# Gather and scatter columns of the next expert pair inside the present pair, down matrices in halves, final norm by token tile

## The edit

On TensorE the gather of pair n+1 is cut in two: the first half stands between the up product and the transposes of pair n, the second between those transposes and the down product. The transposes of the spread matrix of pair n+1 stand before the scatter of pair n. VectorE makes the selection two pairs on, and scales the gathered tokens of pair n+1 ahead of the eviction of pair n's down product. ScalarE makes the scatter columns after the scatter of the pair before. Each down matrix is fetched in two transfers of 1 MB, and the down product waits for the first halves before its first step and for the second halves before its third. The scatter counts each token tile by itself; the final norm and the stores go tile by tile (and half by half for the stores), with the Sqrt table asked for ahead of the squares.

```diff
@@ -553,10 +554,13 @@
                             left(True, k * EARLY + j)
                         sp.dma_start(pair_slot(j)[:, k * DC // 2:(k + 1) * DC // 2, :],
                                      up_half_source(w, L, e, k)).then_inc(up_in[k][j], 16)
-                for e in range(2):
-                    left(False, 2 + e)
-                    sp.dma_start(down_slot(4 + e),
-                                 w2[L, 2 * i + e].rearrange("(p c) n -> p c n", p=P)).then_inc(down_in[e], 16)
+                for k in range(2):
+                    for e in range(2):
+                        if k == 0:
+                            left(False, 2 + e)
+                        sp.dma_start(down_slot(4 + e)[:, 2 * k:2 * k + 2, :],
+                                     w2[L, 2 * i + e].rearrange("(p c) n -> p c n", p=P)[:, 2 * k:2 * k + 2, :]
+                                     ).then_inc(down_in[k][e], 16)
                 sp.reg_add(m, m, 1)
 
             for L in range(LAYERS):
...
@@ -596,9 +600,11 @@
                 sp.nop()
             for s in range(TT):
 
-                sp.wait_ge(fin_out, s + 1)
-                sp.dma_start(out[0, s * P:(s + 1) * P, :], uN[:, s, :]).then_inc(out_done, 16)
-            sp.wait_ge(out_done, 16 * TT)
+                for half in range(HALVES):
+                    cols = slice(half * SLAB, (half + 1) * SLAB)
+                    sp.wait_ge(fin_out, HALVES * s + half + 1)
+                    sp.dma_start(out[0, s * P:(s + 1) * P, cols], uN[:, s, cols]).then_inc(out_done, 16)
+            sp.wait_ge(out_done, 16 * TT * HALVES)
 
 
         @block.gpsimd
...
@@ -978,13 +984,23 @@
 
                 act.wait_ge(*due(rank_ready, 1))
                 passes = act.value_load(npass_i[0:1, 0:1], min_val=1, max_val=MAX_PASSES)
-                def pair():
-                    n = act.snap(u)
+                def scatter_columns(n):
 
                     act.wait_ge(gt_done, n + 1)
                     act.activation(scat[:, 0, :], ps[:, 2, 0:T], ACT.Copy, scale=cst[:, C_MLO:C_MLO + 1])
                     act.activation(scat[:, 1, :], ps[:, 2, 0:T], ACT.Copy,
                                    scale=cst[:, C_MHI:C_MHI + 1]).then_inc(scat_ready, 1)
+
+                def next_scatter_columns():
+
+                    n = act.snap(u)
+                    for s in range(TT):
+                        act.wait_ge(added[s], n)
+                    scatter_columns(n)
+
+                def hidden():
+                    n = act.snap(u)
+
                     act.wait_ge(up_done, n + 1)
                     act.activation(up_sb.rearrange("t (c p) -> t p c", c=FC), ps[:, 1, :].rearrange("t (p c) -> t p c", c=FC),
                                    ACT.Copy).then_inc(up_out, 1)
...
@@ -995,26 +1011,30 @@
 
 
 
-                pair()
+                scatter_columns(act.snap(u))
+                hidden()
                 act.wait_ge(*due(ups_used, 2))
                 for j in range(2):
                     act.wait_ge(ahead_in[1][j], L * 16 + 16)
                     act.activation(pair_slot(j)[:, DC // 2:DC, :], ahead_buf[1][j], ACT.Copy).then_inc(up_in[1][j], 16)
                 with act.Fori(1, PAIRS) as _i:
-                    pair()
+                    next_scatter_columns()
+                    hidden()
                 with act.If(passes > 1):
                     with act.Fori(1, passes) as _p:
                         with act.Fori(0, PAIRS) as _i:
-                            pair()
+                            next_scatter_columns()
+                            hidden()
                     act.nop()
                 act.nop()
 
-            act.wait_ge(added, act.snap(u))
+            act.activation(spare, cst[:, C_ID:C_ID + 1], ACT.Sqrt)
             for s in range(TT):
+                act.wait_ge(added[s], act.snap(u))
                 act.activation(uT[:, s * FC:(s + 1) * FC, :].rearrange("p c t -> p (c t)"), h_sum(s), ACT.Square,
                                accum_out=ss[:, s:s + 1]).then_inc(fin_ss, 1)
-            act.wait_ge(fin_var, 1)
-            act.activation(ss, ss, ACT.Sqrt).then_inc(fin_sq, 1)
+                act.wait_ge(fin_var, s + 1)
+                act.activation(ss[:, s:s + 1], ss[:, s:s + 1], ACT.Sqrt).then_inc(fin_sq, 1)
 
 
         @block.vector
...
@@ -1469,38 +1489,54 @@
 
                 def pair_select(n, i):
 
+                    if n is not None:
+                        dve.wait_ge(xg_done, n)
+                        dve.wait_ge(spread_ready, n * 2)
                     dve.tensor_tensor(sel, two(rank, i).unsqueeze(3).to_broadcast([P, TT, 2, CAP]),
                                       iota.unsqueeze(1).unsqueeze(1).to_broadcast([P, TT, 2, CAP]),
                                       ALU.is_equal).then_inc(sel_ready, 1)
-                def pair_spread(n, i):
+                def pair_spread(n, i, again=True):
 
                     dve.wait_ge(sel_ready, n + 1)
+                    if again:
+                        dve.wait_ge(gt_done, n)
                     for dup in range(2):
                         dve.tensor_tensor(spread[:, :, :, dup, :], sel,
                                           two(tok_w, i).unsqueeze(3).to_broadcast([P, TT, 2, CAP]),
                                           ALU.mult).then_inc(spread_ready, 1)
 
-                def pair_tail(n):
+                def pair_tokens(n):
 
                     dve.wait_ge(xg_done, n + 1)
                     dve.tensor_tensor(xe, ps[:, 0, :].rearrange("p (c s) -> p c s", c=DC),
                                       expert_gain.unsqueeze(2).to_broadcast([P, DC, 2 * CAP]),
                                       ALU.mult).then_inc(xe_ready, 1)
 
+                def pair_tail(n, more=True):
+
                     dve.wait_ge(silu_ready, n + 1)
                     a4 = ps[:, 2, :].rearrange("p (f e w s) -> p f e w s", f=FC, e=2, w=2)
                     dve.tensor_tensor(up_t, silu_t, a4[:, :, :, 1, :], ALU.mult).then_inc(upt_ready, 1)
+                    if more:
+                        pair_tokens(n + 1)
                     dve.wait_ge(y_done, n + 1)
                     dve.tensor_copy(y_sb, ps[:, 3, :]).then_inc(y_out, 1)
                     dve.reg_add(u, u, 1)
 
-                pair_select(dve.snap(u), 0)
+                def pair_two_on(i):
+
+                    n = dve.snap(u)
+                    pair_tail(n)
+                    pair_select(n + 2, i + 2)
+                    pair_spread(n + 2, i + 2)
+
+                pair_select(None, 0)
                 ch.link(dve.tensor_tensor(tok_w, oh1, over(w_1, EXPERTS), ALU.mult))
                 ch.link(dve.tensor_tensor(tok_w2, oh2, over(w_2, EXPERTS), ALU.mult))
                 ch.link(dve.tensor_tensor(tok_w, tok_w, tok_w2, ALU.add))
                 dve.wait_ge(*due(full[bank("counts")], turn("counts")))
                 ch.link(dve.tensor_reduce(cnt1, ps[:, bank("counts"), 0:EXPERTS], AX.X, ALU.max))
-                pair_spread(dve.snap(u), 0)
+                pair_spread(dve.snap(u), 0, again=False)
                 ch.link(dve.tensor_scalar(cnt1, cnt1, float(D), None, ALU.mult))
                 ch.link(dve.tensor_tensor(thr7, cst[:, C_THR:C_THR + MAX_PASSES - 1],
                                           cnt1.to_broadcast([P, MAX_PASSES - 1]), ALU.is_lt))
...
@@ -1509,37 +1545,45 @@
                 dve.wait_ge(*due(rank_ready, 1))
                 dve.sem_inc(np_ready, 1)
 
-                pair_tail(dve.snap(u))
-                with dve.Fori(1, PAIRS) as i:
-                    n = dve.snap(u)
+                def pair_ahead(n, i):
+
                     pair_select(n, i)
                     pair_spread(n, i)
-                    pair_tail(n)
+
+                pair_tokens(dve.snap(u))
+                pair_ahead(dve.snap(u) + 1, 1)
+                with dve.Fori(0, PAIRS - 2) as i:
+                    pair_two_on(i)
+                pair_tail(dve.snap(u))
+                pair_tail(dve.snap(u), more=False)
                 passes = dve.value_load(npass_i[0:1, 0:1], min_val=1, max_val=MAX_PASSES)
                 with dve.If(passes > 1):
                     with dve.Fori(1, passes) as _p:
                         dve.drain()
                         dve.tensor_scalar(rank, rank, -float(CAP), None, ALU.add)
                         dve.drain()
-                        with dve.Fori(0, PAIRS) as i:
-                            n = dve.snap(u)
-                            pair_select(n, i)
-                            pair_spread(n, i)
-                            pair_tail(n)
+                        pair_ahead(dve.snap(u), 0)
+                        pair_tokens(dve.snap(u))
+                        pair_ahead(dve.snap(u) + 1, 1)
+                        with dve.Fori(0, PAIRS - 2) as i:
+                            pair_two_on(i)
+                        pair_tail(dve.snap(u))
+                        pair_tail(dve.snap(u), more=False)
                     dve.nop()
                 dve.nop()
 
```

(77 more changed lines are left out.)

## What the kernel has to compute

```python
# u = rmsnorm(h, norm_ffn_g[i]); expert, weights = two best of 32 for each token
def expert_block(args):
    xb, e = args
    hdn = jax.nn.silu(xb @ w1[e]) * (xb @ w3[e])      # w1, w3: 1024 x 512, w2: 512 x 1024, float32
    return hdn @ w2[e]
...
out = jnp.einsum('nkd,nk->nd', y, weights.astype(y.dtype))
h = h + out.reshape(B, S, D)
...
return rmsnorm(h, final_norm_g)
```

## The kernel as it stood

| | before |
|---|---|
| time, median of 3 runs | 1791.09 us (1790.96 to 1793.93) |
| the profiled execution: its time, its span | 1792.14 us, 1790.3 us |
| TensorE busy | 1501.6 us (84%) |
| VectorE, ScalarE busy | 618.4 us, 524.7 us |
| moved by DMA | 532.94 MB, mean 298 GB/s |
| gather matmuls (L1946) | 117.9 us busy, 1024 of them (32 a pair) |
| down matmuls (L1993) | 181.0 us busy, 119.7 us idle before them, of it 114.9 us until a DMA landed |
| scatter matmuls (L2003) | 118.4 us busy |

### Its profile

How to read it: one execution, slowest core, us unless ns; L and a number is a source line. 1 busy time by engine, 2 the same in 40 slices (tenths; PEclk the granted TensorE clock), 3 DMA queues, 4 the chain that set the end, 5 groups by cost and what they waited for, 6 DMA issues and landing times.

```text
span 1790.3 us, 24014 instructions
## 1 busy us (share of the span) xinstructions
PE 1501.6 (84%) x9680; PEld 1013.8 (57%) x9680; DVE 618.4 (35%) x1012; ACT 524.7 (29%) x819; POOL 58.0 (3%) x102
## 2 busy tenths in 40 slices
PE   5999999999877676767699999999987767676765
PEld 5778889897323232323277978998843323232322
DVE  4657786654000010101054668775520101010101
ACT  4535555553110100000153465635431000000001
POOL 3011000000000000000000200000000000000000
PEclk9999999999998888898999999999989989888988
DMA  8535335754899999999955452357469999999995
GB/s 267 196 118 183 123 141 178 259 223 188 340 425 423 425 423 425 423 425 424 421 192 176 124 193 103 142 193 277 182 262 396 424 425 424 424 424 424 425 423 246
DMA packets 108943, 532.94 MB, mean 298 GB/s; under 512 B 7784, under 2 KB 7976, under 8 KB 67654
## 3 DMA queue, kind: packets, MB, share of 16 engines
q1 hardware_dynamic: 105440, 524.12, 73.4%
q0 software_dynamic: 3424, 7.83, 1.8%
q10 hardware_dynamic: 12, 0.05, 0.0%
HBM read 525.68 MB, written 2.10 MB: 295 GB/s over the span
## 4 chain that ended last, share of the span: by engine, by line
PE 56%; DMA 37%; DVE 3%; ACT 2%; issue 1%; SPq 1%; PEldq 0%; DVEq 0%; ACTq 0%
DMA ring<-in_w_dram 36%; PE ps L1993 10%; PE ps L1612 7%; PE ps L1617 6%; PE ps L1613 6%; PE ps L1646 5%; PE ps L1647 5%; PE ps L1652 5%; PE ps L1962 2%; PE ps L1694 2%; DMA ring<-in_w_xkv_dram 1%; PE ps L1751 1%; PE ps L2003 1%; PE ps L1774 1%; PE ps L1946 1%
## 5 line engine op out<-in xcount | busy, mean ns | idle before, releaser
L1099 DVE TENSOR_TENSOR weight_split<-ring,weight_split 128x1024 fp32r<-128x1024 f32 x224 | 270.5, 1222 | 166.6 <-ACT weight_split L717 163.9
L717 ACT ACTIVATE weight_split<-ring 128x1024 fp32r<-128x1024 f32 x224 | 234.0, 1058 | 227.6 <-PE ps L1652 89.3
L1962 PE MATMUL ps<-ring,big 128*32 128x512 f32 x2048 | 238.7, 608 | 63.3 <-DMA ring<-in_w_dram 35.9
L1993 PE MATMUL ps<-ring,big 128*32 128x512 f32 x1024 | 181.0, 872 | 119.7 <-DMA ring<-in_w_dram 114.9
L1612 PE MATMUL ps<-operand_split,weight_split 128*128 128x256 f32 x896 | 228.3, 292 | 4.8 <-ACT weight_split L717 3.2
L1613 PE MATMUL ps<-operand_split,weight_split 128*128 128x256 f32 x896 | 220.0, 283 | 0.0
L1962 PEld LDWEIGHTS ps<-ring,big 128*32 128x32 f32 x2048 | 74.0, 111 | 206.5 <-issue 206.4
L1612 PEld LDWEIGHTS ps<-operand_split,weight_split 128*128 128x128 f32 x896 | 171.6, 192 | 18.2 <-issue 13.1
L1993 PEld LDWEIGHTS ps<-ring,big 128*32 128x32 f32 x1024 | 46.0, 152 | 231.9 <-issue 226.1
L1613 PEld LDWEIGHTS ps<-operand_split,weight_split 128*128 128x128 f32 x896 | 171.9, 192 | 2.3 <-issue 2.2
L985 ACT ACTIVATE big<-ps,cst 128x256 f32<-128x256 f32 x32 | 15.1, 473 | 524.8 <-PE ps L1951 524.8
(11 more groups left out here) (243 smaller groups left out, 1506.4 us busy)
## 6 DMA issues: line engine op xcount, KB each, us to landing
ring<-in_w_dram SPq DMA_DIRECT2D x248, 1024.0 KB, 17.6
ring<-in_w_dram SPq DMA_DIRECT2D x64, 2048.0 KB, 19.3
ring<-in_w_in_dram SPq DMA_DIRECT2D x28, 2048.0 KB, 8.4
ring<-in_w_xkv_dram SPq DMA_DIRECT2D x8, 2048.0 KB, 7.9
ring<-in_w_attn_out_dram SPq DMA_DIRECT2D x4, 2048.0 KB, 7.7
ring<-in_w_conv_out_dram SPq DMA_DIRECT2D x4, 2048.0 KB, 8.0
ring<-in_w_out_dram SPq DMA_DIRECT2D x4, 2048.0 KB, 7.8
big<-in_w_dram SPq DMA_DIRECT2D x8, 1024.0 KB, 12.9
```

What stands on the lines that cost most here:

```text
L717: act.activation(split_quarter(k, 0), landed_quarter(k), ACT.Copy).then_inc(w_hi, 1)
L1099: dve.tensor_tensor(split_quarter(k, 1), landed_quarter(k), split_quarter(k, 0).bitcast(F32), ALU.subtract).then_inc(w_lo, 1)
L1962: last = pe.matmul(ps[CAP * j:CAP * (j + 1), 1, :], xe[:, k, e * CAP:(e + 1) * CAP], pair_slot(j)[:, k, :], start=(k == 0), stop=(k == DC ...
L1993: last = pe.matmul(ps[CAP * j:CAP * (j + 1), 3, :], up_t[:, f, e, :], w[:, f, half * SLAB:(half + 1) * SLAB], start=(f == 0), stop=(f == F ...
```

## Timing with the edit

About level: a run takes 0.3% less time than it did.

The changed kernel takes 1786.25 us (median of 15 runs, 1783.12 to 1792.83) against 1792.97 us for the kernel before in the same rounds (1790.08 to 1795.43). The ratio is 0.997, 95% interval 0.9962 to 0.9979: faster by 3.8 to 6.8 us, where 8.3 us had been forecast. The two profiled executions are 7.0 us apart (spans 1790.3 and 1783.3 us).

A forecast was written before the change was run, and what follows sets the result against it. The transfer queue, not TensorE, was taken to set the pace in both expert stages. Heads 5 + end 5.8 + layer 0's end 1.5 - halves 4 = 8.3 us faster, giving 1782.8 us, range 1777 to 1787 us.

The forecast's parts named there:

- Steady pairs buy nothing: Steady expert pairs: moving the next pair's gather, 3.5 to 3.7 us a pair, into TensorE's waits gains nothing.
- The halved down matrices slow the queue: Down transfers of the expert pairs: four halves cost 0.13 us a pair more, +4 us over some 30 pairs.
- Head of the stage: Start of each layer's expert stage: earlier issue closes a queue gap, 2.5 us a layer, 5 us for two.
- Tail: End of the kernel: half the down product, squares, table load, normalising and a shorter store save 5.8 us.
- what layer 0 hands on: Passage to layer 1: layer 0's head gain and end saving, less its slower queue, counted as kept, +2.0 us in all.
- The 1.5 us at layer 0's end: End of layer 0: half the down product saved, counted as 1.5 us because the next layer's first slab lands later.

## Afterwards

### Why the forecast had the direction and the places right and the gain too large

- **Steady pairs buy nothing: right.** It was said that the transfer queue paces the expert pairs, so that moving 3.6 us of gather a pair into TensorE's waits gains nothing there. Over 16 pairs a layer the pair period did not fall at all. The moved work only joined two waits on the queue into one of 6.30 us.
- **The halved down matrices slow the queue: right in kind and size.** Forecast 0.13 us a pair and 4 us in all; measured 0.15 us a pair (29.82 for 29.67 us) and 1.9 and 2.2 us in the two layers, from the third pair on. With halves the period was 29.82 us with the overlap and without it; with whole matrices it was 29.67 us with the overlap and without it. So the cut into halves is the cause and the order on TensorE is not: packets of 8 KB take 313.6 ns, those of 16 KB 614.8 ns. The Trainium skill, "DMA: Bandwidth & Descriptors", section "Bandwidth", asks for transfers of 1 MiB or more for at least 75% of the peak. The trace agrees, with 422 GB/s in pieces of 1 MB, and shows that the step to 2 MB is still worth 0.5%.
- **Head of the stage: 2.5 us a layer forecast, 3.3 and 3.0 us measured.** The gap in the queue closed as described: the up transfers that used to be issued at 474.72 us went out at 468.77 us, before the down transfers issued at 460.53 us (9.9 us of traffic) were through. The term was too small because it charged 1.0 us for a delay of those down transfers by the second gather half, and there was none: they were issued at 461.43 us before. So the up transfers went out 5.3 us earlier (5.95 us, less the 0.6 us by which the stage began earlier), where 3.6 us had been counted. The gain is the overlap's: with the overlap and whole down matrices the head of layer 0 won 3.75 us, with the halves and without the overlap 1.3 us. Layer 1's figure is less sure, since the kernel before with only its jump lengthened also won 1.6 us there in its one trace.
- **Tail: 5.8 us forecast, 6.0 us measured, by a path that was partly another.** The norm by tile gives 3 to 4 us (alone it shortened the stretch behind the last down product from 14.2 to 10.5 us); the rest comes with the down matrices in halves. The forecast had the down product wait for its second half. In the trace it never waits: the long wait now stands before the up product, whose second half then runs at the 1.2 GHz level (5.26 us for 3.64), and the down product behind it runs at 2.4 GHz. Halves against whole matrices make 1.8 us at the end (23.07 for 24.9 us; without the overlap 22.83 for 24.71), not 2.6. The overlap itself wins nothing at the end. The Trainium skill, "TensorE: Matmul & The Clock Gate", section "Part 1", says that the clock depends on how busy the array has lately been; the trace agrees, with a granted clock of 0.54 in the 6 us behind a 6.30 us wait.
- **The step that failed: what layer 0 hands on.** The forecast added 2.5 us for layer 0's head and 1.5 us for half a down product saved at its end, less 2 us for the slower queue, +2.0 us in all, as if what one stage wins is won for the next. Measured in the traces, at the start of the second half of a pair's up product, the changed kernel entered layer 0's expert stage 0.61 us ahead and layer 1's 0.08 us ahead: -0.5 us. It came to layer 0's last pair with 1.98 us in hand and lost 1.90 us between the layers.
  - **The 1.5 us at layer 0's end did not arrive.** TensorE began its last scatter there 4.8 us earlier than before (895.04 for 899.81 us). But layer 1 begins with ScalarE's first weight split, which waited in both kernels for layer 1's first slab of weights to land (7.73 and 5.84 us), and that came only 1.87 us earlier (897.43 for 899.29 us). The queue decides here too.
  - **One cause of the loss is shown: a slower jump.** The overlap needs a prologue and a peeled last pair, also in the loop for further passes, which is never entered with these inputs. TensorE's jump over it took 6.24 us for 0.37 us and held back layer 1's first product: 4.98 us after the first weight split, against 2.44 us with that jump shortened. Then the lead lost between the layers was 0.93 us instead of 1.90. With the same jump lengthened to 3.84 us in the kernel before, whose executed work stays the same, the first product came 3.49 us later and 3.46 us of lead were gone by the last weight split. The medians do not settle its price: with the jump shortened the kernel took 1782.28 us (ratio 0.9932 to 0.9969, six runs), an interval that overlaps the changed kernel's, and with the jump lengthened 1792.33 us (0.9998 to 1.0027), which is not clear of no change.
  - **The rest of the loss is only read from traces.** The lead at the weight splits fell from 1.87 to 0.94 us by 925 us and from 0.96 to nothing by 1035 us. After its 3.67 us wait TensorE was granted the 1.2 GHz level from 903.3 to 906.7 us, but the kernel before had a stretch of the same length from 920.7 to 924.1 us, so the clock alone explains no difference. And VectorE waited for the swapped halves of a rotary step, which a transfer brings: they came at 1024.4 us in both traces although the transfer had been issued 0.96 us earlier. Whether this was chance stays open.

The main cause of the measured outcome: the change wins only where the queue does not pace, 6.0 us in the tail and 3.0 us at layer 1's head; the halved matrices take 2.2 us back in layer 1, and layer 0's lead of 3.90 us was spent before layer 1's experts began (1.92 us at its steady pairs, 1.90 us between the layers). By the leads, 6.0 + 3.0 - 2.2 + 0.08 = 6.9 us, which is the 7.0 us between the profiled spans.

### What to carry to other kernels

Where a transfer queue paces a loop, work put into the waits pays at the head and the tail of the stage only, so price those two and the passage to the next stage, and not the loop. Software pipelining adds code: look at what a jump behind the loop has to skip, and keep rarely taken paths in a compact, unpipelined form. Cut only the transfer on whose landing the end depends, since smaller pieces cost every iteration: here 0.15 us a pair for 1.8 us once (a kernel that halves the last transfer alone was not run).

### What was not expected of the hardware

- A compare-and-branch behind a layer's experts took TensorE's sequencer 0.34 to 0.47 us or 3.3 to 6.2 us: behind layer 0 it was 0.37 us when the code of 142 matmuls was skipped (0.47 with the overlap), and 6.24, 5.20 and 4.57 us for 284 and 3.84 us for 426. The length is therefore not the price, only what tips it; and the one of 142 with the overlap took 0.47 us behind layer 0 but 3.32 us behind layer 1, so distance alone does not decide. In all nine long jumps a packet of 16 KB moved on the profile's instruction queue and the jump ended 1.4 to 1.8 us after it; in the seven short ones none did. A wait for code is therefore the likely cause; no run changed the fetch alone, and what decides whether the code is already there was not tried. The Trainium skill, "Advanced Engine Details and Errata", section "Control Flow Timing", gives about 108 ns for a compare-and-branch; here the shortest of these jumps took 343 ns and the longest 6,238.
- Packets of 8 KB and of 16 KB differ by 12.4 ns for the same 16 KB, 2% of their 614.8 ns, at a queue that is full.
- Eight filler matmuls of 128 x 512 in float32 took 6.87 us, 0.86 us each. With TensorE kept busy through the gap between the layers, the 1.2 GHz level from 903.3 us was gone, but one came from 926.3 us. The kernel before has one from 920.7 us.
- One stretch at the lower clock more or less is a matter of the single execution. From 1300 to 1320 us the granted clock was 1.00 in two of the eight traces, those without the overlap and with the jump lengthened, and lower in the six others; the two won 2.5 us there that their edits do not explain.
